# A two-layer streaming encoder in fp32 on one core: the first feed-forward product by seven block products, in two passes over the frames

## The chip, the cores and the metric

One core of a Trainium2 chip. The time is device time of one execution in microseconds (us), the median of several. All matrices are fp32; a product is made of three matmuls in the format fp32r (high × high, high × low, low × high parts), so everything that goes into TensorE first has to be split in a rounded high part and the remainder.

## The reference, cut to what matters

The model works on 1088 frames (1024 of one request, 64 of another), 1024 channels and two layers:

```python
hn = rmsnorm(x, g_mix);  proj = hn @ w_in                       # 1024 x 1024
x = x + jnp.concatenate([y_a, y_b], axis=-1) @ w_out            # y_a: S5 scan, GELU, half-GLU; y_b: pooling
hf = rmsnorm(x, g_ffn)
x = x + jnp.square(jax.nn.relu(hf @ w_ff1)) @ w_ff2             # 1024 -> 4096 -> 1024
```

After two layers follow a final rmsnorm and the outputs (frames, scan states, pooling history). The feed-forward is most of the matrix work: 2 × 1024 × 4096 multiply-adds per frame and layer.

## The kernel before, in words

Channels lie on the 128 partitions, frames in the free dimension: `x` is 8 tiles of 128 channels by T = 1088 frames. PSUM holds two tiles `ps[0]`, `ps[1]` of three banks, and two small banks. The 1088 frames of one output tile are CHUNKS of 408, 408 and 272 columns, one bank each; `products` (line 443) issues nine matmuls for one 128-row block of the contraction: three precision combinations by three column chunks.

Weights come from DRAM as blocks of 128 × 1024 (512 KB) into a ring of two `raw` buffers (`fetch`, line 356, on SyncE's queue). ScalarE makes the high part (`split_hi`, L748), VectorE the low part (`split_lo`, L1033), each in rings of two.

The feed-forward of a layer is a loop over NC = 8 chunks of 512 hidden channels. A chunk has KA = 4 tiles of the first product (8 contraction blocks each, 72 matmuls), then KD = 8 tiles of the second product (4 contraction blocks each, 36 matmuls). A first-product tile goes PSUM → `work_r` on VectorE (relu, times the inverse root mean square: L1514), is squared on VectorE (L1517) and on ScalarE into `hidden_high` (L974), and VectorE subtracts to get `hidden_low` (L1522). A second-product tile is added to `x` on VectorE (`add_to_x`, L1384). The two PSUM tiles alternate: a tile may be overwritten when VectorE has read the one two before it.

`h_high` and `h_low` are the normed input before the division by the root mean square (gain × x): ScalarE and VectorE (`low_h`, L1037) make them tile by tile as the output product of the mixer finishes. The squares for the mean are made by ScalarE (L761), added up by GpSimd (`add_squares`, L1586), summed across partitions by PE (L477), and go through a root on ScalarE (L771) and a reciprocal on VectorE (L1049). Between the layers the same is done tile by tile as the last chunk's second product finishes (`finish`, line 756, and `low_h`).

While layer 0's feed-forward runs, VectorE also prepares the mixer constants of layer 1 (`angles`, `discretised`, `rotations`, `drive_weights`, `carry_weights`, `fix_kernel`), at fixed places of chunks 1 to 6. Every engine's order is written out by hand; engines wait for each other by semaphores. The very last second product (`last_products`, L714) runs over the three column chunks as the outer loop, and the final norm of a chunk (L1554 reciprocal, L1560 outputs) goes beside the products of the next.

## Time and profile before

| | us |
|---|---|
| median of 3 runs | 2159.93 (2158.7 to 2160.5) |
| profiled execution, its own time | 2159.76 |
| its span, first to last instruction | 2157.9 |
| PE busy | 2085.5, 12894 matmuls |
| VectorE (DVE) busy | 1092.7, 1459 instructions |
| ScalarE (ACT) busy | 439.2, 525 instructions |

A row of a group names line, engine, operation, output<-inputs, shapes and count, then busy time and the mean duration of one instruction. A timeline row gives start and duration in us. Matmuls overlap each other in the trace (a matmul of 408 columns shows 0.35 us and the next starts 0.19 us after it), so the cost of a matmul is a stretch divided by its count. A row of windows over all engines lists the stretch and its length, then busy time and count of PE, PEld (weight loads), DVE, ACT and POOL, the granted clock, the DMA share and GB/s.

### The profile page before, as it was taken

What the parts mean: (1) busy time and instruction counts of PE and PEld (TensorE: products, weight loads), DVE (VectorE), ACT (ScalarE), POOL (GpSimd) and SP (SyncE); (2) the same over time, 40 slices, a digit from 0 to 9 for tenths busy, and PEclk for the clock granted to TensorE, in tenths of its full rate; (3) what the DMA queues carried; (4) which work ended last, traced back from release to release, by engine and by line L of the source; (5) the groups of instructions that cost most, each with busy time, mean ns of one, the idle gap of its engine ahead of it and who ended that gap; (6) DMA issues with size and microseconds to landing.
All of it is one profiled execution on the core that took longest, in us unless ns stands there. A gap on an engine that the chain in (4) does not pass through costs nothing.

```text
span 2157.9 us, 29004 instructions
## 1 busy us (share of the span) xinstructions
PE 2085.5 (97%) x12894; PEld 2044.8 (95%) x12894; DVE 1092.7 (51%) x1459; ACT 439.2 (20%) x525; POOL 145.0 (7%) x171
## 2 busy tenths in 40 slices
PE   6989899999999999999999999999999999999997
PEld 6878899999999999999989899999999999999997
DVE  7889555364644435353466745643333434343346
ACT  5222342020111111011232233311010101111112
POOL 0022020000000000000020300200000000000003
PEclk9999999999999999999999999999999999999998
DMA  4526311111111121113124461111111111111112
GB/s 151 153 85 171 93 49 45 49 44 46 69 62 59 49 62 59 51 59 121 68 103 129 120 186 39 40 49 40 49 40 49 43 46 44 45 46 43 48 41 83
DMA packets 68861, 152.64 MB, mean 71 GB/s; under 512 B 8288, under 2 KB 28544, under 8 KB 68352
## 3 DMA queue, kind: packets, MB, share of 16 engines
q1 hardware_dynamic: 49264, 112.63, 16.6%
q0 software_dynamic: 7664, 24.65, 3.8%
q10 hardware_dynamic: 11808, 13.51, 2.1%
q8 instruction: 101, 1.65, 0.3%
q14 instruction: 24, 0.20, 0.0%
HBM read 123.23 MB, written 27.53 MB: 70 GB/s over the span
## 4 chain that ended last, share of the span: by engine, by line
PE 82%; DVE 10%; ACT 4%; issue 2%; DMA 1%; ACTq 0%; SPq 0%; DVEq 0%
PE tile L448 77%; PE tile L714 2%; DVE h_low L1037 2%; DVE x L1384 2%; DVE w_low L1033 1%; ACT h_high L763 1%; ACT w_high L748 1%; DVE dve_products_late L1023 1%; DVE pool_s L1023 1%; PE small L616 1%; PE small L610 1%; DMA w_raw<-w_blocks 1%; PE small L501 1%; DVE states L1023 0%; DVE prep_products L1023 0%
## 5 line engine op out<-in xcount | busy, mean ns | idle before, releaser
L448 PE MATMUL tile<-h_high,w_high 128*128 128x408 f32 (+1 forms) x1920 | 427.5, 331 | 22.3 <-DVE h_low L1037 19.6
L1384 DVE TENSOR_TENSOR x<-tile,x 128x816 f32<-128x816 f32 (+1 forms) x304 | 205.7, 718 | 456.1 <-PE tile L448 440.2
L448 PE MATMUL tile<-h_low,w_high 128*128 128x408 f32 (+1 forms) x1920 | 423.1, 328 | 0.0
L448 PE MATMUL tile<-h_high,w_low 128*128 128x408 f32 (+1 forms) x1920 | 422.8, 328 | 0.0
L448 PEld LDWEIGHTS tile<-h_high,w_high 128*128 128x128 f32 x1920 | 320.9, 188 | 28.6 <-issue 19.0
L748 ACT ACTIVATE w_high<-w_raw 128x1024 fp32r<-128x1024 f32 x162 | 170.4, 1052 | 746.6 <-PE tile L448 728.6
L448 PEld LDWEIGHTS tile<-h_low,w_high 128*128 128x128 f32 x1920 | 320.6, 188 | 1.1
L448 PEld LDWEIGHTS tile<-h_high,w_low 128*128 128x128 f32 x1920 | 320.4, 188 | 1.0
L448 PE MATMUL tile<-hidden_high,w_high 128*128 128x408 f32 (+1 forms) x1440 | 318.3, 329 | 2.1 <-DVE x L1384 1.2
L448 PE MATMUL tile<-hidden_low,w_high 128*128 128x408 f32 (+1 forms) x1440 | 316.3, 328 | 0.0
L448 PE MATMUL tile<-hidden_high,w_low 128*128 128x408 f32 (+1 forms) x1440 | 316.3, 328 | 0.0
L1514 DVE SCALAR_TENSOR_TENSOR work_r<-tile,rms 128x816 f32<-128x816 f32 (+1 forms) x128 | 86.7, 719 | 357.8 <-PE tile L448 357.6
L1033 DVE TENSOR_TENSOR w_low<-w_raw,w_high 128x1024 fp32r<-128x1024 f32 x162 | 202.6, 1251 | 93.5 <-ACT w_high L748 93.4
L448 PEld LDWEIGHTS tile<-hidden_high,w_high 128*128 128x128 f32 x1440 | 239.2, 188 | 8.3 <-issue 7.2
L448 PEld LDWEIGHTS tile<-hidden_low,w_high 128*128 128x128 f32 x1440 | 239.6, 188 | 0.8
L448 PEld LDWEIGHTS tile<-hidden_high,w_low 128*128 128x128 f32 x1440 | 239.6, 188 | 0.7
L974 ACT ACTIVATE hidden_high<-work_r 128x1088 fp32r<-128x1088 f32 x64 | 71.4, 1116 | 636.5 <-DVE work_r L1514 636.5
L1517 DVE TENSOR_TENSOR work_s<-work_r 128x1088 f32<-128x1088 f32 x64 | 82.7, 1292 | 2.2
L1522 DVE TENSOR_TENSOR hidden_low<-work_s,hidden_high 128x1088 fp32r<-128x1088 f32 x64 | 82.2, 1284 | 0.0
L1681 POOL TENSOR_TENSOR rms<-rms,work_s 128x408 f32<-128x408 f32 (+1 forms) x12 | 11.8, 979 | 735.1 <-ACT work_s L1009 734.8
L1037 DVE SCALAR_TENSOR_TENSOR h_low<-x,layer_params,h_high 128x1088 fp32r<-128x1088 f32 x24 | 43.9, 1830 | 27.3 <-ACT h_high L763 27.3
L1586 POOL TENSOR_TENSOR rms<-rms,work_s 128x1088 f32<-128x1088 f32 x12 | 30.6, 2547 | 199.0 <-ACT work_s L761 199.0
(195 smaller groups left out, 1670.5 us busy)
## 6 DMA issues: line engine op xcount, KB each, us to landing
w_raw<-w_blocks SPq DMA_DIRECT2D x164, 512.0 KB, 3.5
x<-x_t ACTq DMA_DIRECT2D x8, 544.0 KB, 11.6
u_blocks<-ua_dram SPq DMA_DIRECT2D x64, 68.0 KB, 2.7
ya_dram<-u_blocks ACTq DMA_DIRECT2D x64, 68.0 KB, 2.7
y_a<-ya_dram POOLq DMA_DIRECT2D x8, 544.0 KB, 4.4
x_kept<-x ACTq DMA_DIRECT2D x8, 544.0 KB, 2.7
cy_dram<-y_quarter POOLq DMA_DIRECT2D x16, 256.0 KB, 2.9
carry_weights<-cy_dram POOLq DMA_DIRECT2D x8, 512.0 KB, 6.8
```

The source lines that it names most:

```text
L448: mm = pe.matmul(ps[tile][:, c, 0:(b - a) * J], lhs, xt[:, k, a * J:b * J], start=(first and n == 0), stop=(last and n == 2))
L714: mm = pe.matmul(out, wt[:, lhs], xt[:, k, cols], start=(k == 0 and n == 0), stop=(k == KA - 1 and n == 2))
L748: act.activation(w_parts(b)[0], raw[:, b % 2, :], ACT.Copy).then_inc(whi_made, 1)
L974: act.activation(ghi[:, m, :], tr[:, :], ACT.Square).then_inc(ghi_made, 1)
L1023: step(v.tensor_tensor(out, a, b, op))
L1033: v.tensor_tensor(lo, raw[:, b % 2, :], f32(hi), ALU.subtract).then_inc(wlo_made, 1)
L1037: v.scalar_tensor_tensor(hlo[:, m, :], x[:, m, :], gain[:, m:m + 1], f32(hhi[:, m, :]), ALU.mult, ALU.subtract).then_inc(h_made, 1)
L1384: ins = v.tensor_tensor(xt, pt_, xt, ALU.add)
L1514: ins = v.scalar_tensor_tensor(out, pt_, 0.0, r, ALU.max, ALU.mult)
L1517: v.tensor_tensor(ts[:, :], tr[:, :], tr[:, :], ALU.mult).then_inc(sq_v, 1)
L1522: v.tensor_tensor(glo[:, m, :], ts[:, :], f32(ghi[:, m, :]), ALU.subtract).then_inc(hid_made, 1)
L1586: pool.tensor_tensor(rms[:, :], rms[:, :], (tr, ts)[m % 2][:, :], ALU.add).then_inc(sq_added, 1)
```

## The change

The first product of a feed-forward chunk is computed in blocks. For 256 hidden channels (one "unit"), the weights are a 2 × 2 of blocks (two 128-channel outputs by two halves of the contraction, 512 wide in the free dimension), the input `b` a 2 × 2 (two contraction halves by two groups of HT = 272 frames). Instead of eight block products, seven are made of sums and differences of the blocks (Winograd's form of Strassen's scheme), and the four output blocks are put together from the seven by seven additions out of PSUM. Since the sums of input blocks need twice the room and more (seven blocks of `b`, each in a high and a low part), the frames are taken in two passes of PT = 544: the loop over the 8 chunks runs first for frames 0 to 543, then for 544 to 1087. That gives 2 × NC = 16 steps `p` per layer, each with two units (7 operands of 128 × 512 each) and eight tiles of the second product (each in two column groups of 272, one operand of 128 × 512 each): OPS = 22 operands per step, in a ring of RING = 6, with four raw buffers. All weights of the feed-forward are fetched twice.

PE. `o` is the block of b, `bank` the PSUM bank of `ps[j]` (i = 3, 4, 5, 6 overwrite what the waits name):

```diff
+UNIT = ((0, 0), (4, 2), (5, 1), (1, 0), (3, 2), (6, 1), (2, 0))
+HID_ORDER = (2, 0, 3, 1)
...
+                def unit(p, j):
+                    u = 2 * (2 * NC * l + p) + j
+                    n0 = OPS * p + 7 * j
+                    for i, (o, bank) in enumerate(UNIT):
+                        wh, wl = operand(l, n0 + i)
+                        pe.wait_ge(op_lo, L + n0 + i + 1)
+                        if i == 0:
+                            if p == 0:
+                                pe.wait_ge(tile_free, LT + T_FF - 1 + j + 2)
+                            if u > 1:
+                                pe.wait_ge(c12_made, u - 1)
+                        if i == 1 and p:
+                            pe.wait_ge(f2_free, KD * (2 * NC * l + p) - 1 + j)
+                        if i > 2:
+                            pe.wait_ge((p1_kept, u2_made, u3_made, c11_made)[i - 3], u + 1)
+                        for k in range(KA):
+                            if p % NC == 0 and j == 0 and i < 2:
+                                pe.wait_ge((bx_made, bt_made)[i], KA * (2 * l + p // NC) + k + 1)
+                            for a, (wt, xt) in enumerate(((wh, bhi), (wh, blo), (wl, bhi))):
+                                mm = pe.matmul(ps[j][:, bank, 0:HT], wt[:, k * P:(k + 1) * P], xt[:, o, k, :],
+                                               start=(k == 0 and a == 0), stop=(k == KA - 1 and a == 2))
+                        mm.then_inc(op_done, 1)
+                def ff2(p, t, ks):
+                    wh, wl = operand(l, OPS * p + 14 + t)
+                    for k in ks:
+                        for a, (wt, xt) in enumerate(((wh, ghi), (wh, glo), (wl, ghi))):
+                            for h in range(2):
+                                mm = pe.matmul(ps[t % 2][:, 1 + h, 0:HT], wt[:, k * P:(k + 1) * P],
+                                               xt[:, k, h * HT:h * HT + HT],
+                                               start=(k == HID_ORDER[0] and a == 0),
+                                               stop=(k == HID_ORDER[-1] and a == 2))
+                    return mm
```

Before the first eight steps of a layer and, inside step 7, before the second eight, `b` is made: ScalarE's `b_high` and `t_high` and VectorE's `b_low(s, k)`, for four k each:

```diff
+                def b_low(s, k):
+                    c = KA * (2 * l + s) + k
+                    f = slice(PT * s, PT * s + PT)
+                    x1 = x[:, k, PT * s:PT * s + HT]
+                    x2 = x[:, KA + k, f].rearrange("p (h n) -> p h n", h=2)
+                    g1, g2 = (lp[:, L_FFN + i:L_FFN + i + 1] for i in (k, KA + k))
+                    v.wait_ge(b1_made, c + 1)
+                    if c:
+                        v.wait_ge(bt_made, c)
+                    tt(tf[:, 0, :], b1[:, HT:PT], b1[:, 0:HT], ALU.subtract)
+                    step(v.scalar_tensor_tensor(tf[:, 2, :], x2[:, 1, :], g2, b1[:, HT:PT], ALU.mult, ALU.subtract))
+                    step.wait()
+                    step(v.scalar_tensor_tensor(tf[:, 1, :], x2[:, 1, :], g2, tf[:, 0, :], ALU.mult, ALU.subtract))
+                    step.wait()
+                    v.scalar_tensor_tensor(tf[:, 3, :], x2[:, 0, :], g2, tf[:, 1, :], ALU.mult,
+                                           ALU.subtract).then_inc(t_made, 1)
+                    v.wait_ge(bhi_made, c + 1)
+                    step(v.scalar_tensor_tensor(blo[:, 0, k, :], x1, g1, f32(bhi[:, 0, k, :]), ALU.mult, ALU.subtract))
+                    step.wait()
+                    v.scalar_tensor_tensor(blo[:, 1:3, k, :], x2, g2, f32(bhi[:, 1:3, k, :]), ALU.mult,
+                                           ALU.subtract).then_inc(bx_made, 1)
+                    v.wait_ge(thi_made, c + 1)
+                    v.tensor_tensor(blo[:, 3:7, k, :], tf[:, :, :], f32(bhi[:, 3:7, k, :]),
+                                    ALU.subtract).then_inc(bt_made, 1)
```

VectorE prepares an operand with `ff_weights(n)`; the block sums of the weights are made in place in the raw buffer:

```diff
+                def ff_weights(n):
+                    p, i = divmod(n, OPS)
+                    j, k = divmod(i, 7)
+                    u = 2 * (2 * NC * l + p) + j
+                    wa, wb = ff_raw(2 * (j % 2)), ff_raw(2 * (j % 2) + 1)
+                    a11, a12, a21, a22 = wa[:, 0:512], wa[:, 512:1024], wb[:, 0:512], wb[:, 512:1024]
+                    if i < 14 and k == 0:
+                        for b in (8 * p + 2 * j, 8 * p + 2 * j + 1):
+                            v.wait_ge(raw_landed[b % 4], ff_landed(l, b))
+                        if u:
+                            v.wait_ge(op_lo, L + n + 1 - (3 if j else 11 if n else 4))
+                        v.tensor_tensor(s1sum[:, :], a21, a22, ALU.add).then_inc(s_made, 1)
+                        v.wait_ge(s_made, 4 * u + 1)
+                        v.tensor_tensor(a21, a11, a21, ALU.subtract).then_inc(s_made, 1)
+                    v.wait_ge(op_hi, L + n + 1)
+                    hi, lo = operand(l, n)
+                    v.tensor_tensor(lo, operand_source(n), f32(hi), ALU.subtract).then_inc(op_lo, 1)
+                    if i < 14 and k == 0:
+                        v.wait_ge(s_made, 4 * u + 2)
+                        v.wait_ge(op_lo, L + n + 1)
+                        v.tensor_tensor(a11, s1sum[:, :], a11, ALU.subtract).then_inc(s_made, 1)
+                    if i < 14 and k == 3:
+                        v.wait_ge(s_made, 4 * u + 3)
+                        v.wait_ge(op_lo, L + n + 1)
+                        v.tensor_tensor(a12, a12, a11, ALU.subtract).then_inc(s_made, 1)
```

ScalarE's `high(n)` copies the operand's high part once product n − 6 is done. VectorE's sums are `sum_u2` (needs product 1 and ScalarE's copy `p1` of product 0), `sum_u3` (product 2), `c11` (3), `c22` and `sum_u4` (4), `c21` (5), `c12` (6); each is one addition of 272 elements of a PSUM bank. `scaled` is relu times the inverse root mean square, 544 elements, in place, and ScalarE squares the result twice (`hsq`, `ghi`). VectorE's order in a step, where `more(p, i)` prepares operand i + 6:

```diff
+                    for j in (*units, 1):
+                        if p or j == 0:
+                            more(p, 7 * j)
+                            sum_u2(p, j)
+                            more(p, 7 * j + 1)
+                            sum_u3(p, j)
+                            more(p, 7 * j + 2)
+                        c11(p, j)
+                        more(p, 7 * j + 3)
+                        c22(p, j)
+                        sum_u4(p, j)
+                        more(p, 7 * j + 4)
+                        c21(p, j)
+                        scaled(p, j, 1)
+                        c12(p, j)
+                        scaled(p, j, 0)
+                        if j == 0:
+                            more(p, 5)
+                        hidden_low(p, j, 1)
+                        if j == 0:
+                            more(p, 6)
+                        hidden_low(p, j, 0)
+                    more(p, 12)
+                    more(p, 13)
+                    if l and p == 2 * NC - 1:
+                        ff_weights(LOPS - 2)
+                        ff_weights(LOPS - 1)
+                        break
+                    for t in range(KD):
+                        if p == NC - 1 and t % 2 == 0:
+                            b_low(1, t // 2)
+                        v.wait_ge(op_done, L + OPS * p + 14 + t + 1)
+                        xt = x[:, t, frames(p)].rearrange("p (h n) -> p h n", h=2)
+                        v.tensor_tensor(xt, ps[t % 2][:, 1:3, 0:HT], xt, ALU.add).then_inc(f2_free, 1)
+                        more(p, 14 + t)
...
```

ScalarE, per unit:

```diff
+                    for j in range(2):
+                        u = 2 * (2 * NC * l + p) + j
+                        n = OPS * p + 7 * j
+                        act.wait_ge(op_done, L + n + 1)
+                        if u:
+                            act.wait_ge(u2_made, u)
+                            act.wait_ge(c11_made, u)
+                        act.activation(p1[:, :], ps[j][:, 0, 0:HT], ACT.Copy).then_inc(p1_kept, 1)
+                        for i in range(5):
+                            high(n + RING + i)
+                            if p == 0 and j == 1 and i == 2:
+                                hidden_squares(u - 1, 1)
+                                hidden_squares(u - 1, 0)
+                        late_unit = p == 0 and j == 0
+                        if not late_unit:
+                            hidden_squares(u, 1)
+                        high(n + RING + 5)
+                        if not late_unit:
+                            hidden_squares(u, 0)
+                        high(n + RING + 6)
```

In step 0 of a layer the sums wait unscaled until the reciprocals are there: PE sums the squares after unit 0 and VectorE makes the first two reciprocals between the sums of unit 1. With the last output product of the mixer, tiles now come in the order 0, 1, 4, 5, 2, 3, 6, 7, and `b_low(0, k)` stands behind the third and fourth (k = 0, 1) and the seventh and eighth of them (k = 2, 3); operands 0 and 1 of the ring are prepared behind the seventh, ahead of `b_low(0, 3)`. Between the layers `finish` and `low_h` run tile by tile beside step 15's second product, as before over all 1088 frames. Layer 1's preparation moves to fixed places in the second product of steps 1 to 14:

```diff
+        ANGLES, DISCRETISED = 1, 2
+        ROTATIONS = {3: 0, 4: 1, 5: 2, 6: 3}
+        DRIVES = {8: 0, 10: 1, 12: 2, 13: 3}
+        KERNELS = {9: 0, 11: 1, 12: 2, 14: 3}
```

(angles and discretised behind tile 1 of steps 1 and 2, rotations behind tile 1, drive weights behind tile 0, carry weights behind tile 2.) In layer 1 the squares of frames 0 to 543 for the final norm are made in step 9, their roots and reciprocal in step 10 and the outputs in step 11; the last second product runs over two column chunks of 272.

## Rows read from the trace of the kernel before

**Rows 1.** The page: busy time and instructions per engine; the chain's shares.

```profile
PE 2085.5 (97%) x12894; PEld 2044.8 (95%) x12894; DVE 1092.7 (51%) x1459; ACT 439.2 (20%) x525; POOL 145.0 (7%) x171
...
PE 82%; DVE 10%; ACT 4%; issue 2%; DMA 1%; ACTq 0%; SPq 0%; DVEq 0%
```

**Rows 2.** Windows: steady stretch over all engines; then two stretches of PE alone.

```profile
1721.80:1817.40 95.60, 95.55 (x577) 94.99 (x577) 35.62 (x41) 12.44 (x13) 0.00 (x0) 1.00 0.14 45
...
2123.97:2130.12 6.15, 6.15 (x34) 1.00 0.01 3
2130.12:2137.69 7.57, 7.57 (x61) 1.00 0.28 105
```

**Rows 3.** Groups by line and shape, VectorE: operation, shapes, count, busy, mean ns.

```profile
L1033 DVE TENSOR_TENSOR w_low<-w_raw,w_high 128x1024 fp32r<-128x1024 f32 x162 | 202.6, 1251 | 93.5 <-ACT w_high L748 93.4
L1384 DVE TENSOR_TENSOR x<-tile,x 128x272 f32<-128x272 f32 x152 | 65.4, 430 | 0.0
L1049 DVE RECIPROCAL rms<-rms 128x408 f32<-128x408 f32 x8 | 21.1, 2674 | 11.2 <-ACT rms L771 11.2
```

**Rows 4.** Timeline, VectorE: start, duration in us.

```profile
642.46 0.68 DVE L1023 TENSOR_TENSOR prep_products<-power_re,bbar_re 128x512 f32<-128x512 f32 x1
643.06 0.69 DVE L1023 TENSOR_TENSOR prep_products<-power_im,bbar_im 128x512 f32<-128x512 f32 x1
643.78 0.69 DVE L1023 TENSOR_TENSOR x_quarter<-prep_products 128x512 f32<-128x512 f32 x1
```

**Rows 5.** Groups by line and shape, ScalarE.

```profile
L748 ACT ACTIVATE w_high<-w_raw 128x1024 fp32r<-128x1024 f32 x162 | 170.4, 1052 | 746.6 <-PE tile L448 728.6 <-DMA w_raw<-w_blocks 18.1
L906 ACT ACTIVATE u_blocks<-small 128x272 f32<-128x272 f32 x32 | 11.0, 395 | 54.3 <-PE small L616 54.3
L1009 ACT ACTIVATE work_s<-x 128x272 f32<-128x272 f32 x4 | 1.7, 430 | 3.2 <-DVE x L1568 3.2
```

**Rows 6.** Timeline: ScalarE, then VectorE, inside a first product.

```profile
1784.03 1.04 ACT L748 ACTIVATE w_high<-w_raw 128x1024 fp32r<-128x1024 f32 x1
...
1785.10 1.23 DVE L1033 TENSOR_TENSOR w_low<-w_raw,w_high 128x1024 fp32r<-128x1024 f32 x1 [0.80 <-ACT w_high L748]
```

**Rows 7.** Timeline of PE, and the chain, at the first feed-forward tile.

```profile
334.14 0.76 PE L448 MATMUL tile<-h_high,w_high 128*128 128x408 f32 x3 [1.58 <-DVE h_low L1037]
...
335.91 1.37 PE small L477 x4
```

**Rows 8.** Timeline between the layers: VectorE, and GpSimd's addition.

```profile
1076.25 1.34 DVE L1037 SCALAR_TENSOR_TENSOR h_low<-x,layer_params,h_high 128x1088 fp32r<-128x1088 f32 x1
1077.51 1.34 DVE L1384 TENSOR_TENSOR x<-tile,x 128x816 f32<-128x816 f32 x2
...
1080.08 2.54 POOL L1586 TENSOR_TENSOR rms<-rms,work_r 128x1088 f32<-128x1088 f32 x1 [4.84 <-ACT work_r L761]
...
1081.13 2.63 DVE L1037 SCALAR_TENSOR_TENSOR h_low<-x,layer_params,h_high 128x1088 fp32r<-128x1088 f32 x1 [2.28 <-ACT h_high L763]
1083.69 0.99 DVE L1384 TENSOR_TENSOR x<-tile,x 128x816 f32<-128x816 f32 x1
```

**Rows 9.** Windows, layer 0: chunks with parts of layer 1's preparation.

```profile
385.40:481.00 95.60, 95.55 (x577) 95.04 (x576) 44.65 (x77) 16.36 (x18) 0.00 (x0) 1.00 0.14 45
481.00:576.70 95.70, 95.65 (x577) 95.05 (x576) 50.81 (x86) 12.50 (x12) 0.00 (x0) 1.00 0.14 45
771.90:870.40 98.50, 98.48 (x616) 97.37 (x616) 44.24 (x54) 14.47 (x16) 3.10 (x5) 1.00 0.18 55
```

**Rows 10.** The chain, then VectorE's timeline, at the end of the kernel.

```profile
2138.54 1.49 PE tile L714 x12
...
2150.03 1.84 DVE L1554 RECIPROCAL rms<-rms 128x272 f32<-128x272 f32 x1
2151.90 3.39 DVE L1560 SCALAR_TENSOR_TENSOR x<-x,layer_params,rms 128x272 f32<-128x272 f32 x8
```

**Rows 11.** Window around two waits of PE in the first mixer.

```profile
148.00:162.00 14.00, 8.66 (x36) 6.33 (x35) 11.74 (x25) 5.02 (x8) 11.51 (x22) 0.88 0.75 208
```

689 lines of the change are left out of this document (461 added, 228 removed).

## The prediction

> **What bounds the kernel now.** First the busy line: TensorE is busy 97% of the span, VectorE 51%, ScalarE 20% [rows 1], and the chain that ended last is 82% PE. Then a steady stretch: eight 512-column chunks of the feed-forward per layer, each 95.6 us for 576 matmuls at full clock, while VectorE works 35.6 us of it [rows 2]. So each layer's feed-forward is 8 × 95.6 = 765 us of pure matmul stream, and only fewer columns or a stall can change it. What matters next is VectorE and ScalarE, which the change loads: what one instruction costs.
>
> A matmul costs its columns: 34 of 408 columns in 6.15 us (each window counts one that began ahead of it: 6.15/33 = 186 ns), 60 of 272 in 7.57 us (126 ns), each with weights of its own [rows 2]. In the steady stream 576 take 95.6 us, 0.4577 ns a column, 124.5 ns for 272. I take 125 ns, bounds 123 and 127.
>
> VectorE [rows 3, 4]: 1.25 us for 1024 elements, 0.69 for 512, 0.43 for 272, 2.67 for a reciprocal of 408. Starts tell more: 512 elements follow at 0.60 us when nothing is waited for (642.46 to 643.06), at 0.72 when the next waits for this one (643.06 to 643.78). So free spacing is about 60 ns + 1.06 ns an element (272: 0.35, 512: 0.60, 544: 0.64) and a dependence adds 0.12. ScalarE [rows 5]: 1.05 us for 1024, 0.39 to 0.43 for 272, by the line between them 0.63 for 512 and 0.65 for 544, some 0.1 less back to back. A hand-over ScalarE to VectorE costs 0.03 us: 1784.03 + 1.04 to 1785.10 [rows 6].
>
> [...]
>
> **The change, in terms.** "Step" is one of the 16 values of p in a layer: 544 frames by 512 hidden channels, two units of seven products, then eight second products.
>
> (1) Columns. A step has 14 products of 12 matmuls and 8 second products of 24, all of 272 columns: 360 × 0.125 = 45.0 us, where half a chunk was 47.8. Over 32 steps −89.6 us (bounds −109 and −72 at 123.3 and 126.6 ns). The Trainium skill (TensorE: Matmul & The Clock Gate, Back-to-back issue gap) speaks against this: it gives 81 ns sustained at 128 columns and 131 at 512, by a straight line 100 at 272 and 117 at 408, so 720 narrow matmuls would take 72 us against 64 and lose 8 us per two steps. The trace's 126 against 186 contradicts it.
>
> (2) The steady stall. VectorE per unit: seven low parts of 512, four block sums of 512, seven sums out of PSUM of 272, four instructions of 544: about 12.2 us, against 84 × 0.125 = 10.5 us of PE. Eight second products add 8 × (0.64 + 0.60) = 9.9 us against 24. So it has room over a step (34.3 of 46), not within the products. Walk, from the first matmul of a step (products end every 1.5 us, seen 0.2 later): ScalarE keeps product 0 by 2.1 and has the next high part at 2.6; low part 2.66 to 3.27, U2 to 3.6; the other unit's three block sums and first low part (0.72+0.60+0.72+0.60) to 6.3; U3 6.6; next high part waits for the block sum, low 7.05 to 7.65; C11 8.0; low 8.6; C22 and U4 9.3; low and sum 10.6; C21 11.1; scaling 11.7; C12 12.2; scaling 12.8. ScalarE meanwhile squares twice for each half with a high part between: high part at 13.6, VectorE low and hidden-low to 14.9, next high part 15.2, low and hidden-low to 16.5, low 17.1, U2 of unit 2 done 17.5. PE wanted that at 10.5 + 6.0 = 16.5, and the kept product 0 of unit 2 (ScalarE 15.5) at 15.0. So 1.1 us are lost. Unit 2 then has no block sums and stays level (C21 21.7, last hidden-low 26.1, wanted 26.6), but VectorE reaches the first second-product's addition just late (0.2). With restarts 1.5 us per step; 30 regular steps: +45 (bounds 0.3 and 3 us: 9 to 90). Cover: two products, 3 us, between a product and whoever reuses its bank.
>
> (3) Start of each feed-forward. Now PE fills the wait for the last output tile with k = 0 to 6 of the first tile and loses 1.6 us, about 4.0 with the sums of squares and restarts [rows 7]. After, product 0 needs the last pair of tiles after 9 matmuls. VectorE holds an addition, four differences, three low parts (4.3 us), ahead of them the first operand with three sums (2.65 + 0.7), and GpSimd's additions of 2.54 us stall it: 2.63 us for what takes 1.34 alone [rows 8]. From the end of the output product E: first pair's low 2.5, operand 0 and 1 to 6.5, addition 7.8, b ready 13.8 and 15.0. Products 0 and 1 end at E+15.7, not 3.0. In that step two such reciprocals [rows 3] stand in the queue ahead of U3 and of the scaling: stalls of 0.5, 1.5, 1.7, 2.7. The step ends at E+65.4, against 45 + 4.0: +16.4, and 1.4 within the output product, where VectorE has two whole conversions in a row. Two layers: +35.6 (bounds 15 and 50).
>
> (4) Second half's b in the last step of the first half: four times 4.25 us on VectorE, where about 8.7 of 24 are free: 17.0 − 8.7 = 8.3 per layer, +16.6 (10 to 25).
>
> (5) Between layers. For each of 8 tiles: addition 0.7, square and high part 2.3, low part 2.55 with GpSimd beside it [rows 8], one after another, 5.55 us. Before, PE had 6.0 us of matmul per tile to cover it (6.2 from 1077.51 to 1083.69); now 3.0. Additions at 5.5, 9.7, then every 5.55; the weights of the next tile are split after the seventh, at 44; that tile ends at 56.3 where 36 is its work: +20 (12 to 26).
>
> (6) Layer 1's preparation in layer 0. VectorE's extra is 44.65 − 35.6 = 9.0, 15.2 and 8.6 us per chunk [rows 2, 9]: in two, three, and two bursts (six dependent-and-free instructions of 512: 4.1, of 576: 4.5). With a tile of 6 us each was hidden. Now the second product has 3 us per tile and two tiles of cover: a burst after tile 1 costs what exceeds 3.5 (2.7 and 5.4 in all), drive weights of 4.1 after tile 0 cost 2.3 four times, carry weights of 4.5 after tile 2, behind an operand of 2.65, cost 2.7 four times: +28 (8 to 35).
>
> (7) Final norm of the first half, beside: recip and outputs of 0.5 to 0.7 us fit in the second product; the two roots lie in ScalarE's tight stretch: +1.5. Tail: now 17.9 us from the last product (2140.05) to the end, ending in a reciprocal of 272 (1.84) and eight outputs (3.39) [rows 10]. After: late addition 2.3 + 0.4, square 0.4, addition 0.8, sum 0.5, root 0.5, reciprocal 1.8, eight outputs 3.4, store 2.6: 13.2. −4.7.
>
> (8) Clock. Between 148 and 162 us PE waited 3 us twice and the granted clock averaged 0.88 [rows 11], 1.2 GHz for part of it. The waits of (3) and (5) are longer: +4 (0 to 12).
>
> Feed-forward weights are fetched twice: the DMA share of 0.14 [rows 9] at most doubles, and each raw buffer is refilled with at least 4 us in hand, so I take nothing.
>
> Sum: −89.6 + 45 + 35.6 + 16.6 + 20 + 28 + 1.5 − 4.7 + 4 = +56.4. On the span 2157.9 that is 2214.3; the execution's own time is 1.9 above its span and 0.2 under the median, so **2216 us**.
>
> **Rivals.** *The queues keep up (faster).* If VectorE's stretch from product 0 to unit 2's U2, 14.9 us, is 13.8 or less, (2) vanishes; the same shortening by some 15% takes (3) to 28, (4) to 11.6, (5) to 16, (6) to 17. −89.6 + 28 + 11.6 + 16 + 17 + 1 − 4.7 + 3 = −18: 2142. For: VectorE is under 75% over a step, and rows 4 show it starting early. Against: the same rows are in my walk. It decides below 90 us of losses. *Stalls feed back (slower still).* PE restarts after each wait, products slip, ScalarE's high parts (which wait for products) slip, VectorE follows: 3 us per step, +45: 2261. For: three queues wait on each other in order. Against: hand-overs cost 0.03. *Narrow matmuls don't scale:* if 272 columns cost 140 ns in these short groups, 32 × 360 × 0.015 = +173: 2389; against it, rows 2. *Nothing:* losses near 90 by chance.
>
> **Chances.** Forecast 0.55 (own range 2180 to 2245), keep up 0.20, feed back 0.18, narrow 0.02, near nothing 0.05. The range, 2135 to 2255, takes in the forecast's own, what lies near nothing, some two thirds of keep-up's spread (2120 to 2165) and the lower half of feed-back's (2240 to 2280). A measurement tells 0.2% (4 us) from nothing. Faster 0.20, within 0.05, slower 0.75.
>
> **What would show it.** (1) a stretch without waits: 12 matmuls of 272 per 1.5 us. (2) in a regular step of layer 1, period 46.5 and PE waiting for ScalarE's copy and for U2 in the second unit; a period at 45.2 would refute it, one over 49 is the second rival. (3) 12 us of waits for b at the start, then for U3 and C11. (4) the eighth step some 8 us longer. (5) PE half idle at the layers' border. (6) steps of layer 0 longer than those of layer 1 by 2 to 5 us. (7) 13 us after the last product. Wrong sign: if these losses sum to under 90 us.

## The result

The changed kernel takes 2249.56 us (median of 4 runs, 2249.2 to 2252.1), the one before 2160.22 (4 runs): a ratio of 1.0417, 95% interval 1.0399 to 1.0435. The forecast was 2216 us, slower, from losses in the in-order queues that exceed what the seventh part of the first product saves. Sign and kind of loss came out. The time lies 34 us above the forecast: inside the range, 5 us above the likeliest case's own range (2180 to 2245), and nearer to the figure of the rival that stalls feed back (2261). That nearness is chance: a regular step takes 47.05 us, and by that rival it would take over 49.

In the fences below, a windows row has the window in us, its length, then busy time (and instructions) of PE, PEld, DVE, ACT, POOL, the granted clock, the DMA share and GB/s. First the page of the changed kernel: the busy line.

```profile
PE 2060.1 (92%) x15200; PEld 2005.6 (89%) x15200; DVE 1708.3 (76%) x2835; ACT 845.2 (38%) x1406; POOL 146.5 (7%) x173
```

Beside [rows 1], VectorE's busy time went from 1093 to 1708 us and TensorE's only from 2086 to 2060. What TensorE waited for, as total us, number of waits, longest us (L789 is a first product, L799 a second product, L543 a product outside the feed-forward):

```profile
PE tile L799 <- DVE x L1964: 51.0, 52, 3.9
PE tile L789 <- ACT p L1190: 19.6, 30, 1.2
...
PE tile L789 <- DVE b_low L1805: 14.3, 2, 7.2
PE tile L543 <- DVE x L1638: 12.1, 3, 4.5
PE tile L789 <- issue: 9.6, 2, 4.8
PE tile L543 <- DVE w_low L1275: 8.9, 3, 6.7
PE tile L789 <- DVE u L1824: 8.3, 29, 0.3
```

The second line is the kept product 0 of the second unit and the last one is U2: the two waits that the prediction's walk ended in, once in each of some 30 steps. The first is the second product's tile waiting for an addition. The waits are made of many pieces, so the windows say more. Of the changed kernel: the two units and the second product of a regular step of layer 1; the output product of layer 0; from it to the end of step 0; step 11 of layer 0; the second product of step 7; the border of the layers; what follows the last product.

```profile
1614.07:1636.62 22.55, 21.66 (x171) 21.28 (x169) 19.38 (x36) 10.41 (x19) 0.00 (x0) 1.00 0.32 103
1636.62:1661.09 24.47, 24.32 (x194) 24.13 (x193) 15.99 (x25) 7.77 (x13) 0.00 (x0) 1.00 0.24 79
271.65:326.95 55.30, 50.20 (x290) 49.37 (x288) 32.34 (x39) 21.65 (x26) 14.19 (x6) 0.94 0.09 29
271.65:394.01 122.36, 101.61 (x656) 98.57 (x655) 89.81 (x120) 48.68 (x71) 17.96 (x7) 0.92 0.18 63
898.54:953.33 54.79, 50.98 (x395) 49.73 (x393) 39.51 (x66) 19.25 (x34) 1.50 (x2) 0.94 0.27 87
1824.74:1856.89 32.15, 26.81 (x194) 26.43 (x193) 30.34 (x51) 18.55 (x29) 0.00 (x0) 0.89 0.19 61
1137.28:1196.18 58.90, 43.42 (x274) 42.00 (x273) 32.34 (x27) 25.18 (x28) 17.59 (x7) 0.88 0.51 189
2234.95:2247.60 12.65, 0.86 (x4) 0.30 (x2) 7.91 (x14) 1.28 (x3) 1.84 (x3) 0.67 0.49 176
```

A regular step is 22.55 + 24.47 = 47.0 us against half of 95.6 before [rows 2]. Step 11 of layer 0 is 54.8, with layer 1's preparation and a clock of 0.94. Of the 32.15 us of step 7's second product VectorE is busy 30.34. The output product (288 matmuls in both kernels) took 48.4 us before, in both layers, read from its first to its last matmul.

**Where the 89.7 us of the span come from**, by starts of matmuls, over both layers. A regular step takes 47.05 us, in the first experiment's kernel 45.67, and without any wait 45.28, which the first experiment works out.

| place | measured, us | forecast, us |
|---|---|---|
| (1) columns: 32 x (45.28 - 47.8) | -80.6 | -89.6 |
| (2) stall: 47.05 - 45.67 = 1.38 in the units of 30 steps, +41.4; 0.39 in the second product of 32 steps, +12.5 | +53.9 | +45 |
| (3) output product 55.2 and 55.6 for 48.4: +14.1; from its end to the end of step 0: 67.0 against 45.67 + 4.2: +34.3 | +48.4 | +35.6 |
| (4) second half's b in step 7: 7.6, and 0.4 to 0.7 in the unit behind it | +16.4 | +16.6 |
| (5) border of the layers | +16 | +20 |
| (6) layer 1's preparation: 54.2 over 24.5 a second product, 12 of it as before | +42.2 | +28 |
| (7) norm beside +1.0; behind the last matmul of the last product 12.65 for 15.1 | -1.4 | -3.2 |
| (8) clock as a term of its own | in (3) to (6) | +4 |
| first mixer -1.3, last second product of the kernel before (50.6 for a share of 47.8) -2.8, rest | -5.2 | 0 |

### The profile page after: what moved, and what is told of

Same layout as the page of the kernel before. It is cut to its first block and busy times, and to the rows that moved or that the text cites. A ratio compares the mean times of both kernels' runs of the same rounds, so it can differ in the third digit from the quotient of the medians.

```text
span 2247.6 us, 37942 instructions
## 1 busy us (share of the span) xinstructions
PE 2060.1 (92%) x15200; PEld 2005.6 (89%) x15200; DVE 1708.3 (76%) x2835; ACT 845.2 (38%) x1406; POOL 146.5 (7%) x173
## 5 line engine op out<-in xcount | busy, mean ns | idle before, releaser
L789 PE MATMUL tile<-b_high,w_high 128*128 128x272 f32 x1200 | 353.2, 294 | 48.9 <-DVE b_low L1805 14.3
L789 PE MATMUL tile<-b_high,w_low 128*128 128x272 f32 x1200 | 348.8, 291 | 0.0
L789 PE MATMUL tile<-b_low,w_high 128*128 128x272 f32 x1200 | 348.2, 290 | 0.0
L799 PE MATMUL tile<-hidden_high,w_high 128*128 128x272 f32 x1328 | 286.1, 298 | 43.6 <-DVE x L1964 42.9
L1964 DVE TENSOR_TENSOR x<-tile,x 128x544 f32<-128x544 f32 x248 | 178.9, 721 | 183.2 <-PE tile L799 182.7
L799 PE MATMUL tile<-hidden_low,w_high 128*128 128x272 f32 x1328 | 281.3, 294 | 0.0
L789 PEld LDWEIGHTS tile<-b_high,w_high 128*128 128x128 f32 x1200 | 228.3, 190 | 58.6 <-issue 33.5
L799 PE MATMUL tile<-hidden_high,w_low 128*128 128x272 f32 x1328 | 279.4, 292 | 0.0
L799 PEld LDWEIGHTS tile<-hidden_high,w_high 128*128 128x128 f32 x1328 | 213.9, 194 | 52.5 <-issue 52.2
L789 PEld LDWEIGHTS tile<-b_low,w_high 128*128 128x128 f32 x1200 | 228.3, 190 | 0.3 <-issue 0.3
L789 PEld LDWEIGHTS tile<-b_high,w_low 128*128 128x128 f32 x1200 | 227.9, 190 | 0.0
L799 PEld LDWEIGHTS tile<-hidden_low,w_high 128*128 128x128 f32 x1328 | 215.4, 194 | 0.0
L799 PEld LDWEIGHTS tile<-hidden_high,w_low 128*128 128x128 f32 x1328 | 215.0, 194 | 0.0
L789 PE MATMUL tile<-b_high,w_high_more 128*128 128x272 f32 x592 | 172.8, 292 | 9.4 <-ACT p L1190 6.1
L789 PE MATMUL tile<-b_high,w_low_more 128*128 128x272 f32 x592 | 171.3, 289 | 0.0
L789 PE MATMUL tile<-b_low,w_high_more 128*128 128x272 f32 x592 | 170.7, 288 | 0.0
L1775 DVE TENSOR_TENSOR w_low<-w_raw_more,w_high 128x512 fp32r<-128x512 f32 x216 | 146.2, 685 | 15.8 <-ACT w_high L1134 15.7
L799 PE MATMUL tile<-hidden_high,w_high_more 128*128 128x272 f32 x656 | 138.3, 292 | 8.3 <-DVE x L1964 8.1
```

The source lines that it names most:

```text
L789: mm = pe.matmul(ps[j][:, bank, 0:HT], wt[:, k * P:(k + 1) * P], xt[:, o, k, :], start=(k == 0 and a == 0), stop=(k == KA - 1 and a == 2))
L799: mm = pe.matmul(ps[t % 2][:, 1 + h, 0:HT], wt[:, k * P:(k + 1) * P], xt[:, k, h * HT:h * HT + HT], start=(k == HID_ORDER[0] and a == 0), ...
L1775: v.tensor_tensor(lo, operand_source(n), f32(hi), ALU.subtract).then_inc(op_lo, 1)
L1964: v.tensor_tensor(xt, ps[t % 2][:, 1:3, 0:HT], xt, ALU.add).then_inc(f2_free, 1)
```

## The experiments

Theory: VectorE's and ScalarE's queues, each in order, hand something over late in front of TensorE, because too much stands ahead of it; where VectorE is not full, another order gives the time back. Rivals: TensorE and its narrow matmuls are the bound; the queues are full, so that another order only moves the wait; the clock is what costs. All times below stand beside 2249.6 (changed). The kernel before took 2158 to 2159 us beside the experiments and 2160.2 beside the changed kernel, so a difference of 2 us in a whole time says nothing by itself.

**1. Less work for VectorE.**

```diff
-v.tensor_tensor(lo, operand_source(n), f32(hi), ALU.subtract).then_inc(op_lo, 1)
+cols = slice(0, 512 if n < RING or n >= LOPS - 2 else 64)
+v.tensor_tensor(lo[:, cols], operand_source(n)[:, cols], f32(hi)[:, cols], ALU.subtract).then_inc(op_lo, 1)
```

> The changed kernel with the low part of a feed-forward weight block made of 64 of its 512 columns (the first six of a layer and the last two are whole; the other columns keep what they had, so the output isn't the reference's). TensorE's work, waits and transfers stay as they are; VectorE loses about 0.5 us per block, 22 blocks and some 11 us per step. Theory (the in-order queues of VectorE and ScalarE cost what exceeds 45.0 us in a step): a regular step of layer 1 comes down from 47.05 to 45.0 to 45.5 us, the excesses of layer 0's steps (42 us) at least halve, and the time falls by 70 to 100 us, to 2150 to 2180 us. Rival (TensorE or its narrow matmuls are the bound, or the transfers are): the step stays within 0.3 us of 47.05 and the time within 15 us of 2249.6.

Measured: 2183.7 us, ratio to before 1.0115 (1.0076 to 1.0155), 66 us less than the changed kernel. Windows, a regular step of layer 1:

```profile
1611.92:1657.59 45.67, 45.52 (x362) 45.33 (x361) 26.00 (x60) 18.25 (x32) 0.00 (x0) 1.00 0.27 93
```

TensorE's work is the same and the step is 1.38 us shorter, so these 1.38 us were waits and not work. The fall of the whole time stayed just short of the forecast (70 to 100), since preparation and step 7 still stall. In the units no wait is left: 168 matmuls in 21.17 us, 126.1 ns each by their starts. In the second product (24.5 us) one wait is left, at its third tile. TensorE's waits in the window above, then timelines of TensorE and VectorE:

```profile
PE tile L799 <- DVE x L1966: 0.2, 1, 0.2
```

```profile
1638.88 0.41 PE L799 MATMUL tile<-hidden_high,w_low 128*128 128x272 f32 x2
1639.44 0.49 PE L799 MATMUL tile<-hidden_high,w_high 128*128 128x272 f32 x2 [0.15 <-DVE x L1966]
1639.77 0.41 PE L799 MATMUL tile<-hidden_low,w_high 128*128 128x272 f32 x2
...
1638.57 0.72 DVE L1966 TENSOR_TENSOR x<-tile,x 128x544 f32<-128x544 f32 x1 [1.63 <-PE tile L799]
```

Two matmuls otherwise start every 0.25 us; here two take 0.56 and the next two 0.33, together 0.39 us more than their work. The two halves of the hidden input come one after another, so TensorE gives tiles 0 and 1 their contraction blocks in turn. Tile 0 is complete only six matmuls (0.75 us) ahead of tile 2, which writes over its banks, and VectorE's addition of tile 0 alone takes 0.72. VectorE was not late there: it stood waiting for tile 0 for 1.63 us (0.43 in the changed kernel). The 190 other spacings of the second product have a mean of 125.5 ns. Without any wait a step would take 168 x 0.1261 + 192 x 0.1255 = 45.28 us. No second product of eight tiles took less than 24.47 us in any kernel here, and a kernel with another order of the first two tiles was not run.

**2. Eight products again, by TensorE's count.**

```diff
-for k in range(KA):
+for k in range(KA) if i else (0, 1, 2, 3, 0, 1, 2, 3):
```

> The changed kernel with product 0 of each unit computed twice into the same bank (the second writes over the first, the output stays): 12 matmuls of 272 columns more per unit, 1.51 us, 96.6 us in all 64 units, which takes TensorE back to the arithmetic of eight products. Theory (stalls come from queues that lag behind the products): the extra 1.5 us at the start of a unit gives the kept product and U2 the time they lack, so a regular step of layer 1 takes 48.0 to 48.4 us where 47.05 + 3.02 = 50.1 would be the sum, and the time rises by 40 to 60 us, to 2290 to 2310 us. Rival (TensorE is the bound, with a fixed loss per step): 50.1 us a step and 2346 us.

Measured: 2303.7 us, 1.0672 (1.0627 to 1.0717), +54. A regular step:

```profile
1747.73:1796.45 48.72, 48.56 (x387) 48.37 (x386) 35.32 (x60) 18.30 (x32) 0.00 (x0) 1.00 0.27 87
```

45.67 + 3.03 = 48.70: 3 us of work were added and 1.7 us of time (the step came out 0.3 above the forecast's 48.4), and the 1.38 us of stall are gone with VectorE's work as it was (35.3 us). So a regular step lacks slack between the products, not throughput. Whether stalls feed back can't be seen here, because none is left in the units; what speaks against that rival is the period of 47.05 us itself, and experiment 3, where 0.9 us of waits less gave 0.89 us of the step.

**3. The order in a step.**

```diff
 high(n + RING + 5)
+if p and j == 0:
+    keep_p1(p, 1)          # the kept product of unit 2; it stood behind high(n + RING + 6)
 hidden_squares(u, 0)
...
 hidden_low(p, j, 1)
+sum_u2(p, 1)               # it stood behind more(6), hidden_low(p, 0, 0), more(7)
 more(p, 6)
 hidden_low(p, j, 0)
+sum_u3(p, 1)               # it stood behind more(8); more(11) goes behind scaled(p, 1, 1)
```

> The changed kernel with two pieces of queue order changed in the steps from 1 on: ScalarE keeps product 0 of the second unit before the last hidden squares of the first, not behind them and a weight block; VectorE forms U2 of the second unit before one low part of a weight and one of the hidden, and U3 right behind these. Nothing is added or left out. Theory (the walk of the queues in the prediction: 0.65 us of a step are the kept product, 0.29 U2, each late by the work ahead of it): the waits of product 3 and product 4 of the second unit go, the step takes 46.0 to 46.5 us, and the time falls by 18 to 33 us, to 2217 to 2232 us. Rival (the queues as a whole have too much to do, so what is put ahead makes something else late): the step stays at 46.8 to 47.3 and the time within 8 us.

Measured: 2225.3 us, 1.0308 (1.0278 to 1.0338), -24. A regular step:

```profile
1692.47:1738.63 46.16, 45.96 (x362) 45.42 (x361) 35.22 (x60) 18.19 (x32) 0.00 (x0) 1.00 0.29 92
```

The waits for the kept product and U2 are gone. 0.89 of 1.38 us came back; the rest is 0.17 in the units (21.35 for 21.17) and 0.3 in the second product (24.8 for 24.5). Step 7 became 2.2 us longer.

**4. The preparation in parts.** The functions of the preparation (angles, discretised, rotations, drive weights, carry weights) become generators, which yield (pause) between their parts; they are advanced behind two to four tiles of the second product, as tiles 1 and 3 or 1, 3, 5 and 7, and the turns come behind tile 5.

```diff
-if p in DRIVES and t == 0:
-    drive_weights(1, DRIVES[p])
+if t in SPREAD[p]:
+    next(parts, None)
```

> The changed kernel with layer 1's preparation on VectorE cut into parts of at most about 2.2 us, each behind another tile of the second product, in place of one burst of 4 to 13 us behind one tile; the turns on TensorE and ScalarE come two tiles later. Nothing is left out. Theory (a tile of the second product gives 3.0 us of cover with a depth of two tiles, so a burst of more stalls TensorE, and what the stall makes the clock fall to costs more): of the 54 us by which layer 0's second products exceed 24.5 us each, 25 to 40 go, with most of the half-clock stretches between 560 and 1060 us; time 2210 to 2225 us. Rival (VectorE is full over the whole step in layer 0, so it doesn't matter where the work stands): the excesses move into the units, and the time stays within 10 us of 2249.6.

Measured: 2212.7 us, 1.0250 (1.0220 to 1.0280), -37. Windows, steps 11 and 12 of layer 0:

```profile
876.96:926.05 49.09, 48.04 (x394) 46.98 (x393) 39.46 (x66) 19.25 (x34) 1.51 (x2) 1.00 0.30 97
926.05:977.97 51.92, 48.96 (x403) 47.84 (x402) 43.54 (x74) 20.23 (x36) 3.10 (x5) 1.00 0.31 103
```

Step 11 went from 54.79 to 49.09 with VectorE's busy time unchanged (39.51, 39.46): the length of a burst stalled TensorE, not the amount of work. What remains of step 11, 2.05 us for a quarter's kernels, is TensorE's own work, as in the kernel before. Step 12 has 0.87 us of turns besides and is still 2.0 us longer than that work explains. The granted clock of step 11 went from 0.94 to 1.00.

**5. The edges.**

```diff
-WOA_READY = {2: 0, 3: 1, 6: 2, 7: 3}
+WOA_READY = {2: 0, 4: 1, 6: 2, 7: 3}
...
-if i == 6:                 # high(0), high(1); ff_weights(0), ff_weights(1)
+if i == 5:
...
-low_h(t, 8 + t, gain)
+if t: low_h(t - 1, 7 + t, gain)      # and low_h(7) behind the last addition
```

> The changed kernel with three places of queue order changed at the edges of the feed-forward, nothing added or left out: the second of the four b blocks is formed behind tile 4 of the output product, not behind tile 3; the first two weight blocks are converted behind tile 5, not behind tile 6 and a b block; and at the border of the layers VectorE adds tile t before the low part of h of tile t-1. Theory (each wait there is for work that stands behind other work in VectorE's queue): the output product's 55.2 us come near the 48.4 of before (-5 to -7 a layer), the 4.8 us ahead of the first product go and the last b block comes 3 to 5 us earlier, the border's 58.9 us come down to 45 to 50; in all -25 to -35 us, 2214 to 2225 us. Rival (VectorE has as much work as time there, slowed by GpSimd's sums beside it): the waits only change their names, -8 us or less.

Measured: 2232.7 us, 1.0339 (1.0321 to 1.0357), -17: between theory and rival. Windows, the output product and from its start to the end of step 0:

```profile
272.16:322.00 49.84, 48.16 (x290) 47.39 (x288) 34.59 (x36) 18.44 (x22) 12.91 (x5) 1.00 0.10 32
272.16:391.02 118.86, 99.65 (x656) 96.45 (x655) 93.97 (x120) 48.69 (x71) 18.09 (x7) 0.93 0.19 65
```

The border came down from 58.9 to 47.8 us, as forecast. At the start the output product gave back 5.5 us and the gap behind it 2.7, but step 0, counted from its own first matmul, took 67.0 us for 62.1: only 3.5 us a layer stayed. There the rival holds: from the output product's end on VectorE has hardly a gap.

**6. What the clock costs at the start.**

The wait for weight block 0 stands behind the first fillers here.

```diff
+if p == 0 and j == 0 and i == 0 and k in (0, 3):
+    for _ in range(57 if k else 38):
+        pe.matmul(ps[0][:, 2 if k else 1, 0:HT], yah[:, 0, 0:P], yah[:, 0, 0:HT], start=True, stop=True)
```

> The changed kernel with 38 matmuls of 272 columns (4.8 us) in the wait between the output product and the first product of each feed-forward, and 57 (7.2 us) in the wait for the last b block, into banks that are written over later; they compute nothing that is used. It asks what the half clock behind these two waits costs. Theory (TensorE's waits bring the granted clock to half, 13.7 us at each layer's start, and some 30 matmuls behind them take 0.227 us and not 0.126): the half-clock stretch at 331 and at 1458 us goes, and step 0 ends 1.5 to 3.5 us earlier in each layer, -3 to -7 us in all. Rival (the queues of VectorE are as far behind there that the clock costs nothing): the time stays within 2 us; if the fillers hold TensorE up, it rises by up to 3.

Measured: 2251.1 us, 1.0424 (1.0406 to 1.0442). The same 13.66 us in the changed kernel, then with the fillers:

```profile
331.16:344.82 13.66, 5.70 (x23) 5.41 (x24) 11.78 (x17) 7.05 (x12) 2.59 (x1) 0.50 0.17 64
```

```profile
331.16:344.82 13.66, 12.63 (x98) 12.19 (x98) 11.77 (x16) 6.97 (x11) 2.64 (x1) 1.00 0.22 81
```

Without them TensorE had waited 4.8 us and did nine matmuls before it waited 7.2 more, at 1.2 GHz; with them the clock stays at 2.4 GHz and TensorE does 75 matmuls more. Counted from the end of the output product, TensorE is done with products 0 and 1 1.4 us earlier (16.5 us for 17.9), but the step takes 62.2 us and not 62.1. The rival holds: half the clock costs nothing at this place, because TensorE waits for VectorE again right behind.

**7. The three edits together** (3, 4 and 5).

> The changed kernel with all three edits of queue order together: the swap in the steps, the preparation cut into parts, the edges. Theory (the losses lie at places of their own and add up): -24 (swap) -37 (preparation) and what the edges alone bring, -25 to -35: 2153 to 2166 us, within 8 us of the kernel before. Rival (they draw on the same spare time of VectorE, so each takes from the others): 2175 us or more.

Measured: 2170.9 us (2166.7 to 2176.6), 1.0056 (1.0042 to 1.0071). With what the edges really bring, 2249.6 - 24 - 37 - 17 = 2171.6: the three add up. The forecast missed by the edges' share alone, which it had taken from experiment 5's forecast.

**8. GpSimd's additions beside the start.**

```diff
-pool.tensor_tensor(rms[:, :], rms[:, :], (tr, ts)[m % 2][:, :], ALU.add).then_inc(sq_added, 1)
+f = slice(0, 64 if phase % 2 and phase < 4 else T)
+pool.tensor_tensor(rms[:, f], rms[:, f], (tr, ts)[m % 2][:, f], ALU.add).then_inc(sq_added, 1)
```

> The changed kernel with GpSimd's seven additions of squares for the second norm of each layer (the ones beside the output product) made 64 of 1088 columns wide, so the norm's sum is wrong beyond them; all waits stay. It asks whether GpSimd's additions slow VectorE where it prepares b: b_low of 544 elements took 2.9 us and not 0.79, w_low of 1024 took 2.7 and not 1.25, whenever they began under such an addition. Theory (each such instruction of VectorE loses 1.5 to 2.1 us, 4 or 5 of them in each layer, and the start of the feed-forward goes by VectorE): the instructions return to 0.79 and 1.25 us, step 0 ends 5 to 9 us earlier in each layer counted from the output product's first matmul, and the time falls by 10 to 18 us. Rival (the length of those instructions is their own, or the start waits for ScalarE and TensorE, not for VectorE): less than 3 us.

Measured: 2227.8 us, 1.0320 (1.0301 to 1.0339), -22, above the expected span. Groups on VectorE from 300 to 345 us, the changed kernel:

```profile
L1805 DVE SCALAR_TENSOR_TENSOR b_low<-x,layer_params,b_high 128x544 fp32r<-128x544 f32 x3 | 6.6, 2203 | 0.1
L1275 DVE TENSOR_TENSOR w_low<-w_raw,w_high 128x1024 fp32r<-128x1024 f32 x1 | 2.7, 2715 | 3.8 <-ACT w_high L889 3.8
```

and with narrow additions on GpSimd:

```profile
L1805 DVE SCALAR_TENSOR_TENSOR b_low<-x,layer_params,b_high 128x544 fp32r<-128x544 f32 x3 | 2.4, 785 | 0.1
L1275 DVE TENSOR_TENSOR w_low<-w_raw,w_high 128x1024 fp32r<-128x1024 f32 x1 | 1.2, 1226 | 3.8 <-ACT w_high L889 3.8
```

The output product takes 49.4 us here for 55.2: of (3)'s +7 per layer, 5.9 go with GpSimd's additions, which fall on VectorE's preparation of b. The order of experiment 5 alone had brought it to 49.8, so the late b blocks need both, the order and the slowed instructions, and either edit alone takes most of the delay away.

**9. Finer order, then a shorter reciprocal.** In the combined kernel:

```diff
 more(p, 8)
-more(p, 9)
 c11(p, j)
+more(p, 9)
...
 more(p, 12)
-more(p, 13)
...
 v.tensor_tensor(xt, ps[t % 2][:, 1:3, 0:HT], xt, ALU.add).then_inc(f2_free, 1)
+if t == 0: more(p, 13)
```

> All three edits of queue order as before (the swap, the preparation in parts, the edges), and in each regular step two weight blocks more moved behind the operation that TensorE waits for: weight block 9 of VectorE's list behind the sum C11 of the second unit, and block 13 behind the first addition of the second product. Nothing is added or left out. Theory (what is left of the stall, 46.17 against 45.65 us with no wait, is these two: 0.17 us at product 6 of the second unit, 0.30 us at the second product's third tile, each behind one or two low parts of 0.6 us): regular steps of 45.7 to 45.8 us, the time falls by 8 to 13 us from 2170.9 to 2158 to 2163. Rival (the queue is full and the stall moves on): within 3 us of 2170.9.

Measured: 2168.8 us, 1.0046 (1.0028 to 1.0065). The rival was right. Windows of the units and of the second product of a regular step:

```profile
1681.19:1702.37 21.18, 21.18 (x171) 21.18 (x170) 18.18 (x34) 10.31 (x19) 0.00 (x0) 1.00 0.24 72
1702.37:1727.35 24.98, 24.59 (x194) 24.18 (x193) 17.00 (x27) 7.88 (x13) 0.00 (x0) 1.00 0.32 109
```

The units have no wait left (21.18 for 21.35), and the second product lost the same 0.2 (24.98 for 24.82).

In step 0 and step 1, in addition:

```diff
-inverse(2 * l + 1, (0,))      # 408 columns; (1,) 408 and (2,) 272 likewise
+part_inverse(0, 0, HT)        # 272; then 272:544, and 544:1088 in step 1
```

> As the kernel just before, and the reciprocal of the second norm is taken over the 544 columns of the first pass in step 0 (two of 272) in place of 816 (two of 408, 2.69 us each), and over the other 544 in step 1. VectorE loses 2 x 0.85 = 1.7 us ahead of step 0's first hidden low part and 1.8 in its second product. Theory (step 0 has no gap on VectorE, so TensorE gets back what VectorE gets): step 0 ends 1.5 to 2.5 us earlier in each layer, and the 3.6 us reciprocal in step 1 costs at most 0.5: 2 to 5 us less than the kernel just before, 2154 to 2160 us, level with the kernel before. Rival (step 0 waits for ScalarE's and TensorE's hand-overs): no change.

Measured: 2166.7 us, 1.0039 (1.0025 to 1.0052). Step 0 took 64.9 us for 66.95: TensorE got 2.0 us for VectorE's 1.7. In all -2.1 us, no more than the noise of the whole times, but the windows show where it went: of the 4.1 of two layers, 1.2 were lost again in the two steps 2, which took 0.6 us longer.

**10. Order once more.**

```diff
-if t == 0: more(p, 13)
+if t == 1: more(p, 13); more(p, 14)      # behind the second addition
...
+if t == 6: split_lo(NB); continue        # low_h(5) to low_h(7) follow the last addition
```

> As the kernel with the reciprocal cut, with two changes of order. In a regular step weight blocks 13 and 14 stand behind the second addition of the second product (block 13 between the first and the second made the second late: 25.0 us a second product where 24.5 has no wait). At the border of the layers the low part of layer 1's first weight block stands ahead of the low part of h(5), behind which TensorE waited 6.8 us. Theory (what counts is which operation stands ahead of one that TensorE waits for): second products of 24.5 to 24.7 us, regular steps 45.7 to 45.9, -8 to -12 us; the border 2 to 4 us shorter; 2166.7 becomes 2151 to 2157 us, faster than the kernel before by 0.1 to 0.4%. Rival (the full queue moves the stall): 2163 us or more.

Measured: 2164.3 us, 1.0028 (1.0016 to 1.0039). The rival was right. The border gave 4.1 us, but the second products stayed at 25.0, and that of step 12 of layer 0 took 1.7 us more (32.2 for 30.5). TensorE's waits between 1540 and 1725 us, and the end of a unit on VectorE (timeline: start, duration; L1896 is C12, L1908 the scaling, L1915 the hidden low part):

```profile
PE tile L799 <- DVE hidden_low L1915: 1.0, 4, 0.2
PE tile L799 <- DVE x L2010: 0.6, 4, 0.2
```

```profile
1654.46 0.69 DVE L1805 TENSOR_TENSOR w_low<-w_raw,w_high 128x512 fp32r<-128x512 f32 x1
1655.06 0.43 DVE L1896 TENSOR_TENSOR hidden_r<-tile,u 128x272 f32<-128x272 f32 x1
1655.60 0.73 DVE L1908 SCALAR_TENSOR_TENSOR hidden_r<-hidden_r,rms 128x544 f32<-128x544 f32 x1
...
1657.59 0.73 DVE L1915 TENSOR_TENSOR hidden_low<-hidden_squares,hidden_high 128x544 fp32r<-128x544 f32 x1 [0.64 <-ACT hidden_high L1171]
```

In the swapped order block 11 stands ahead of C12, behind which scaling, square and low part follow one another, and the second product now waits for that chain as well (the hidden low part, first line). That reading was not tried: a kernel with block 11 elsewhere was not run, so what 0.3 to 0.5 us a step are made of stays open.

**11. The squares on VectorE.**

```diff
 add_to_x(LT + T_WOA + i, m)
+if i > 1:
+    add_square(i - 1)         # v.tensor_tensor(rms, rms, (tr, ts)[...], ALU.add); GpSimd's go
...
+add_square(7)                 # the last, behind ff_weights(3)
```

> As the kernel just before, with the seven additions of squares for the second norm of each layer on VectorE (1.28 us each) and not on GpSimd, under whose additions an instruction of VectorE took 1.5 to 2.1 us longer. Nothing is left out. Theory (near the start of the feed-forward, where VectorE is full, an addition on GpSimd costs VectorE more than the addition itself): step 0 ends 1 to 4 us earlier in each layer, 2 to 8 us in all, 2144 to 2153 us. Rival (only some of the additions collide, and VectorE's own 9 us come in full): 3 to 8 us slower than the kernel just before.

Measured: 2150.6 us (2146.7 to 2152.9), 0.9959 (0.9945 to 0.9972): 13.7 us less than the kernel just before, more than forecast, and 0.4% faster than the kernel before the change. The same window as in experiment 5 (output product to end of step 0):

```profile
272.93:381.34 108.41, 98.15 (x656) 95.96 (x655) 85.44 (x126) 48.77 (x71) 0.00 (x0) 0.97 0.22 71
```

It was 116.8 with the additions on GpSimd. VectorE does 7 x 1.28 us more and is busy 5.2 us less in it, because nothing is slowed any more; the output product is back at 48.4 us, and the wait behind it (1.9 us) is gone. The two starts gave 16.7 us, 3 more than the whole: 1.5 were lost in step 7 of layer 0, the rest is spread.

## Why the prediction was right, and where its sizes were off

What held: the sign, and the mechanism that carries it. Experiment 1 takes work from VectorE alone and the stall in the units goes; experiment 2 gives slack alone and it goes; experiment 3 moves the two instructions that the walk named, and 0.89 of 1.38 us go. The measured sum is 33 us above mine, and no single term makes it: (1) 9, (2) 9, (3) 13 and (6) 14 too low, less 12 us in the other terms and what I had not counted.

(1) The price was too low by 0.8 ns. I had 126 ns from sixty matmuls of 272 and 124.5 from the steady wide stream [rows 2] and took 125; the narrow row was the right one, with 126.1 in the units and 125.5 in the second product. 0.28 us a step make 9 us; the measured -80.6 lies inside my bounds of -109 and -72 (worked out at 123.3 and 126.6 ns, while the text before takes 123 and 127, which give -113 and -67). By an estimate from the figures of the Trainium skill (TensorE: Matmul & The Clock Gate, Back-to-back issue gap) a matmul of 272 columns would cost 100/117 = 0.85 of one of 408. The runs give 125.5 to 126.1 over 186 [rows 2], 0.67 to 0.68, where the columns alone give 0.67. So a loss of its kind is there, but of 1 to 2%.

(2) 1.77 us per step for 1.5. In the units it is 1.38, of which the waits for the kept product (0.6) and U2 (0.3) are as forecast. In the second product I had 0.2 and a restart at the addition, and 0.39 came, but not for my reason: VectorE was not late, TensorE's own order closes tile 0 late (experiment 1). The sum of (1) and (2) is -26.7 for -44.6. The period alone (47.05 against 46.5) hides that each missed by 9 us, since it holds both. The walk on two spacings of VectorE, 0.60 us free and 0.72 for an instruction that waits for the one before it [rows 4], carried this: with 0.72 for the free ones too it would have given a longer stall than the 1.38 us measured.

(3) Counted from the end of the output product I was right within 2 us (step 0 ends at E+67.0, forecast 65.4; products 0 and 1 at E+17.9, forecast 15.7). The term failed on the output product itself, +7 a layer for +1.4: I let GpSimd's additions slow VectorE behind E [rows 8] and not ahead of it, where the other b blocks are made. Experiments 8 and 11 show it. The first product also waited 4.8 us for weight block 0, behind the third b block.

(4) came out. (7) rests on a misread row: in the kernel before, 2140.05 is where the chain leaves TensorE [rows 10], not the end of the last product, whose last matmul starts at 2142.69:

```profile
2142.69 0.28 PE L714 MATMUL tile<-hidden_high,w_low_last 128*128 128x272 f32 x1
```

So the tail fell from 15.1 us to 12.65 and not from 17.9, and the forecast's own pieces add up to 12.7 and not to 13.2. The -4.7 would have been -2.4. (5) was 4 us too high. The queue did run one after another, and experiment 5's order freed 11 us.

(6) 42 for 28, outside my bounds of 8 to 35: a carry-weight burst cost 4.5 to 5.7 us beyond TensorE's own part, where I had 2.7; a drive-weight burst 2.4, 2.4 and 3.9 for 2.3. The cause, a burst longer than two tiles' cover, is shown by experiment 4. Part of the excess is the clock behind such a wait: about 100 matmuls of 272 columns in these second products (step 7's left out) started 0.227 us apart and not 0.126, some 10 us, in stretches that vanish with the bursts.

(8) As a term it was ill-formed. By the starts of the matmuls (0.227 us apart for 0.126 at 272 columns, 0.341 for 0.186 at 408) the matmuls at 1.2 GHz took some 32 us more over the whole kernel than at 2.4 GHz (before: 7), but experiment 6 shows that at the start of the feed-forward, where the longest such stretch lies, they cost nothing. Here half the clock cost time only where TensorE did not wait again right behind. In (6) it did not wait again, and there it cost.

Rivals: that the queues keep up was refuted by the period, that stalls feed back by the same period, which it puts over 49 us, that narrow matmuls cost 140 ns by the 125.5 to 126.1 ns measured. Fetching the weights twice cost nothing that a wait shows: the share of DMA in a regular step is 0.24 to 0.32, and no wait of TensorE there ends in a DMA.

## What to carry to other kernels

When a change takes work from the bounding engine and adds to one with room on average, sum the added work between a result and the instruction that reuses its buffer, not over the loop: here VectorE was busy 35 of 47 us and the units still lost 1.4 us a step, and 85 us came back by moving its work about, all but 2 us of it without taking any away. Once the queue is dense, a next move only shifts the wait (experiments 9 and 10). Cut side work into pieces shorter than the cover of a tile, and put first in the queue what the bounding engine waits for. Take the price of a narrow instruction from a row of that width; at 360 instructions a step and 32 steps 0.8 ns too little were 9 us. And measure that price by the spacing of neighbours, not by a stretch divided by its count: one wait of 0.39 us in a second product looks like 2 ns on each of its 192 matmuls.

## What was not expected of the hardware

An addition of 1088 elements on GpSimd (2.54 us) holds up VectorE's instructions with both inputs in SBUF: 2.9 us for 0.79 (544 elements), 2.7 for 1.23 (1024). In the changed kernel, ahead of the first product:

```profile
325.51 2.62 POOL L2008 TENSOR_TENSOR rms<-rms,work_r 128x1088 f32<-128x1088 f32 x1 [6.34 <-ACT work_r L1171]
325.79 2.93 DVE L1805 SCALAR_TENSOR_TENSOR b_low<-x,layer_params,b_high 128x544 fp32r<-128x544 f32 x1
```

At the start of the feed-forward it is dearer than the same addition on VectorE (1.28 us). Additions that read PSUM keep their length there (0.71 us for 544 elements at the border, in the kernels of experiments 9 and 10), where the additions on GpSimd in their turn took 3.3 to 3.4 us. Back-to-back matmuls of 272 columns took 126.1 ns in the units, 125.5 ns in the second product and 124.7 ns where they alternate with wide ones in the kernel before; what makes these small differences was not tried. A reciprocal takes 6.5 ns an element on VectorE (2.67 us for 408), six times an addition.
